# Merge stage with whole accumulators in turn, the modulation inside its units, and pages of V issued by Pool

## What was changed

Three things change together.

1. **Pages of V.** SP loads only K; the loop of Pool, new in phase 3 (`value_pages`), reads the page numbers of V, waits for the same semaphore `spv_half` and issues the same 64 loads on Pool's queue.
2. **Accumulators.** In the merge a gate always goes to `acc(0)` and a branch, whole, to `acc(1)`: gate h, branch, gate f, branch. DVE multiplies a whole branch by its gate in one instruction, and the second product is written over `gate_f`.
3. **Modulation.** `ada_tile` goes. The 9 conditions, padded to 32 columns (`c_wide`, made by Pool when the phase starts), become the weights, and 128 columns of `ada_w` the moving side, in four groups of 32 columns of the PE array. Two of the eight slices are done after each half of a gate (`mod_pair`), so four pairs make the 512 values of a group. ACT copies bank 6 to `mod_cols`, PE transposes that into bank 7, and DVE adds the bias for all four tiles at once. The loads are two slices by 512 columns into two buffers in turn, still 32 of 512 KB.

```diff
@@ SP, phase 3
-            for part in range(2):
-                load_pages(page, sV, cv_v, sv_landed, part)
-            page = page_numbers(1)
-            for part in range(2):
-                sp.wait_ge(sk_tr, 4 * part + 4)
-                load_pages(page, sK, ck_v, sk_landed, part)
-            with sp.Fori(1, NB - 1) as b:
+            with sp.Fori(0, NB - 1) as b:
                 page = page_numbers(b + 1)
                 for part in range(2):
                     sp.wait_ge(sk_tr, 8 * b + (4 * part + 4))
                     past_waits(sp, "sp")
                     load_pages(page, sK, ck_v, sk_landed, part)
-                page = page_numbers(b)
-                for part in range(2):
-                    sp.wait_ge(spv_half, 2 * b + (part - 1))
-                    past_waits(sp, "sp")
-                    load_pages(page, sV, cv_v, sv_landed, part)
...
@@ Pool, phase 3
+            def value_pages(b, after=None):
+                page = [pool.value_load(pages[0:1, bass.ds(b * NPG + t, 1)], min_val=0, max_val=NPHYS - 1)
+                        for t in range(NPG)]
+                for t in range(NPG):
+                    if after and t % 4 == 0:
+                        pool.wait_ge(spv_half, 2 * b + (t // 4 - 1))
+                        past_waits(pool, "pool")
+                    pool.dma_start(sV[:, t, :], cv_v[bass.ds(page[t], 1), :, :].rearrange("a p n -> p (a n)"))\
+                        .then_inc(sv_landed[t // 4], 16)
+            value_pages(0)
+            with pool.Fori(1, NB) as b:
+                value_pages(b, after=True)
@@ Pool, phase 5
             load_br(0, 0)
             load_br(1, 1)
+            pool.memset(c_wide, 0.0)
+            pool.drain()
+            pool.tensor_copy(c_wide[:, :, 0:NC], c_act[:, :].rearrange("p (c k) -> p k c", k=KD)).then_inc(c_spread, 1)
+            for i in range(4 * KD):
+                if i >= 2:
+                    pool.wait_ge(ada_used, KD + i - 1)
+                k, at = 2 * (i % 4), P * NM1 + 512 * (i // 4)
+                pool.dma_start(ada_rest[i % 2], ada_v[:, k:k + 2, at:at + 512]).then_inc(ada_rest_landed[i % 2], 16)
+                d = (i - 5) // 4
+                if i % 4 == 1 and 0 <= d < KD - 2:
+                    pool.wait_ge(br_ready, 2 * d + 2)
+                    load_br(d + 2, d % 2)
@@ ACT, phase 5
-                        ACTIVATE(dst, acc(slot), ACT.Sigmoid).then_inc(acc_read, 1)
+                        ACTIVATE(dst, acc(0), ACT.Sigmoid).then_inc(acc_read, 1)
+                    act.wait_ge(ada_used, 8 * it + (KD + 4 * dd + 4))
+                    act.wait_ge(mod_tr, 2 * it + dd + 1)
+                    ACTIVATE(mod_cols, bank(6, 0, P), ACT.Copy).then_inc(mod_copied, 1)
                     act.wait_ge(br_added, 2 * it + dd + 1)
@@ DVE, phase 5
                     lo(U_MG, 4, it, 2 * dd + 1)
                     lo(U_MG, 4, it, 2 * dd + 2)
+                    for j, (out, gate) in enumerate(((dst, gate_h), (gate_f, gate_f))):
+                        dve.wait_ge(acc_read, 4 * it + (U_MG + 2 * dd + j + 1))
+                        dve.wait_ge(br_ready, 4 * it + (2 * dd + j + 1))
+                        v.tensor_mul(out, acc(1), gate).then_inc(br_read, 1)
                     dve.drain()
-                    v.tensor_add(dst, dst, br_tmp)
+                    v.tensor_add(dst, dst, gate_f)
                     dve.drain().then_inc(br_added, 1)
+                    at = 8 * it + (NM1 + 4 * dd)
+                    dve.wait_ge(mod_tr, 2 * it + dd + 2)
+                    v.tensor_tensor(mod[:, bass.ds(at, 4), :], ..., ALU.add).then_inc(mod_added, 1)
@@ PE, phase 5
+            pe.wait_ge(c_spread, 1)
+                    def mod_pair(i):
+                        pe.wait_ge(ada_rest_landed[i % 2], 32 * d + (16 * (i // 2) + 16))
+                        if i == 0:
+                            pe.wait_ge(mod_copied, d + 1)
+                        for k in (2 * i, 2 * i + 1):
+                            for c in range(4):
+                                last = mm(bank(6, 0, P)[32 * c:32 * c + 32, :], c_wide[:, k, :],
+                                          ada_rest[i % 2][:, k % 2, P * c:P * c + P], start=(k == 0), stop=(k == KD - 1))
+                        last.then_inc(ada_used, 1)
+                    def gate(j):
+                        pe.wait_ge(w_lo_ready, n + 1)
+                        pe.wait_ge(w_hi_ready, n + 1)
+                        pe.wait_ge(acc_read, n)
+                        for k in range(KD):
+                            last = channel_tile(slot, 0, k)
+                            if k == KD - 1:
+                                last.then_inc(unit_done, 1)
+                            if k % 4 == 3:
+                                mod_pair(2 * j + k // 4)
+                    def branch(j):
+                        if j == 0:
+                            pe.wait_ge(br_landed[dd], 32 * it + 32)
+                        pe.wait_ge(br_read, 4 * it + (2 * dd + j + 1))
+                        for k in range(4):
+                            for a, b in PIECES:
+                                last = mm(acc(1)[:, a:b], w_br[:, 4 * j + k, :], mix[:, (G, 0)[j] + k, a:b],
+                                          start=(k == 0), stop=(k == 3))
+                        last.then_inc(br_ready, 1)
+                    gate(0)
+                    branch(0)
+                    gate(1)
+                    branch(1)
+                    pe.wait_ge(mod_copied, d + 2)
+                    pe.wait_ge(mod_added, d + 1)
+                    tr(bank(7, 0, P), mod_cols, ident[:, :]).then_inc(mod_tr, 1)
```

More of the change, by code:

```diff
@@ L213, in build_layer @@
         br_landed = [sem("br_landed0"), sem("br_landed1")]
-        br_ready, br_read, br_added, ada_rest_landed, ada_rest_read = map(
-            sem, ("br_ready", "br_read", "br_added", "ada_rest_landed", "ada_rest_read"))
+        br_ready, br_read, br_added, mod_copied, mod_tr, mod_added, c_spread = map(
+            sem, ("br_ready", "br_read", "br_added", "mod_copied", "mod_tr", "mod_added", "c_spread"))
+        ada_rest_landed = [sem("ada_rest_landed0"), sem("ada_rest_landed1")]
         ss_tr, ms_ready, rstd_ready, rb_ready, rb_copied, x1_ready, x1_stored, xT_ready = map(
@@ L341, in build_layer @@
         br_raw = [cut(KD * T, 1024), cut(KD * T + 1024, 1024)]
-        ada_raw = cut(KD * T + 2048 + 3 * T, 1024)
-        gate_h, gate_f, br_tmp = (cut(KD * T + 2048 + T * i, T) for i in range(3))
+        gate_h, gate_f = (cut(KD * T + 2048 + T * i, T) for i in range(2))
+        mod_cols = cut(KD * T + 2048 + 2 * T, P)
+        ada_rest = [cut(KD * T + 2048 + 3 * T + 1024 * i, 2, 512) for i in range(2)]
+        c_wide = cut(KD * T + 4096 + 3 * T, KD, 32)
         yT = cut(0, KD, T)
@@ L1327, in _ @@
             phase_end(dve, "dve", 4)
+            dve.sem_inc(mod_added, 1)
+            dve.sem_inc(br_read, 1)
             with dve.Fori(0, KD // 2) as it:
@@ L1811, in _ @@
                     d = 2 * it + dd
-                    def ada_tile(m, gate_after):
-                        pe.wait_ge(ada_rest_landed, 64 * d + (16 * m + 16))
-                        pe.wait_ge(*gate_after)
-                        w = ada_raw.rearrange("p (k n) -> p k n", n=P)
-                        for k in range(KD):
-                            last = mm(bank((6, 7, 7, 7)[m], 0, NC), w[:, k, :], c_cols[:, k, :], start=(k == 0),
-                                      stop=(k == KD - 1))
-                        last.then_inc(ada_used, 1)
@@ L1822, in branch @@
-                    def branch(first):
-                        for i in range(first, first + 3):
-                            a, b = PIECES[i % 3]
-                            if i in (0, 1):
-                                pe.wait_ge(ada_rest_read, 4 * d + i + 1)
-                            elif i == 4:
-                                pe.wait_ge(ada_rest_read, 4 * d + 3)
-                            else:
-                                pe.wait_ge(br_read, 6 * d + {2: 1, 3: 3, 5: 4}[i])
-                            for k in range(4):
-                                kw = k if i < 3 else HH + k
-                                km = G + k if i < 3 else k
-                                last = mm(bank(BR_BANK[i], 0, b - a), w_br[:, kw, :], mix[:, km, a:b], start=(k == 0),
-                                          stop=(k == 3))
-                            last.then_inc(br_ready, 1)
```

40 lines of the change are left out of this document (7 added, 33 removed).

## The program it belongs to

```python
def layer(x, c, ...):
    mod = silu(c) @ ada_w + ada_b                      # 6 x 1024 values for each of the 9 conditions
    sh1, sc1, gt1, sh2, sc2, gt2 = split(mod, 6)
    h = rmsnorm(x, n1_pre) * (1 + sc1) + sh1
    y = token_mixer(h)
    x = x + gt1 * rmsnorm(y, n1_post)
    h = rmsnorm(x, n2_pre) * (1 + sc2) + sh2
    return x + gt2 * rmsnorm(square(relu(h @ w_up)) @ w_down, n2_post)

def token_mixer(h):
    hq, hf, hi, hg, fq, fk, fv, ff, mg = split(h @ w_in)   # mg: 2 x 1024 gates
    o_h = hgrn(...)                                    # 4 heads of 128: recurrent branch
    o_f = softmax_attention(...)                       # 8 heads of 64; a sample also attends to 1024 cached rows,
                                                       # which lie in 8 pages named by page_table
    g_h, g_f = split(sigmoid(mg))
    return (g_h * (o_h @ w_br_h) + g_f * (o_f @ w_br_f)) @ w_out
```

## The kernel as it stood

| what | value |
|---|---|
| median of 3 runs | 2245.48 us (2239.95 to 2260.92) |
| profiled execution, its own time | 2241.75 us |
| span of its trace | 2240.3 us |
| mean granted clock of TensorE | 0.949 |
| busy PE, DVE, ACT, POOL | 90%, 33%, 29%, 17% |

### Profiler output for the unedited kernel

The page is one execution under the profiler, slowest core; times in us unless marked ns, Lnnn a source line. Parts: engine busy times, 40 slices in busy tenths (PEclk is TensorE's granted clock), DMA queues, the critical chain, the costliest instruction groups (busy, mean ns, idle before and its releaser), DMA issues.

```text
span 2240.3 us, 33191 instructions
## 1 busy us (share of the span) xinstructions
PE 2025.3 (90%) x12934; PEld 1727.4 (77%) x12934; DVE 746.0 (33%) x1048; ACT 638.7 (29%) x874; POOL 372.7 (17%) x341
## 2 busy tenths in 40 slices
PE   5898996767999998999999996799999999999995
PEld 2776785545787786878888795699999999999994
DVE  3634334432535542111111315522222222322244
ACT  6544434222332332011010222322222322222232
POOL 2312102000102112011010224121302113031100
PEclk9999999888999999999999996899999999999996
DMA  7101102665111022223221312011111111111122
GB/s 260 48 21 40 39 20 64 216 209 167 29 50 46 19 58 68 76 75 89 70 84 57 118 46 90 19 48 47 38 46 47 45 39 47 47 37 47 47 99 80
DMA packets 148746, 156.35 MB, mean 70 GB/s; under 512 B 9361, under 2 KB 120626, under 8 KB 147522
## 3 DMA queue, kind: packets, MB, share of 16 engines
q1 hardware_dynamic: 133472, 109.37, 15.9%
q0 software_dynamic: 12192, 39.11, 5.4%
q10 hardware_dynamic: 3010, 6.90, 0.8%
HBM read 139.58 MB, written 15.76 MB: 69 GB/s over the span
## 4 chain that ended last, share of the span: by engine, by line
PE 39%; issue 36%; DVE 7%; POOL 6%; SPq 3%; POOLq 3%; ACT 3%; DMA 1%; DVEq 1%; PEld 1%; ACTq 0%; PEldq 0%
PE psum L267 23%; POOL work L703 6%; PE psum L1835 5%; PE psum L1818 2%; PE psum L1592 2%; SPq L423 2%; POOLq L681 2%; SPq L419 2%; DVE work L1293 1%; PE psum L1605 1%; DVE nmax L1135 1%; ACT work L828 1%; DVE work L1382 1%; PE psum L1667 1%; ACT work L839 1%
## 5 line engine op out<-in xcount | busy, mean ns | idle before, releaser
L267 PE MATMUL psum<-h_hi,w_hi 128*128 128x288 f32 (+1 forms) x2016 | 457.1, 336 | 30.2 <-DVEq L1429 12.6
L267 PE MATMUL psum<-h_lo,w_hi 128*128 128x288 f32 (+1 forms) x2016 | 450.3, 332 | 0.0
L267 PE MATMUL psum<-h_hi,w_lo 128*128 128x288 f32 (+1 forms) x2016 | 449.4, 332 | 0.0
L267 PEld LDWEIGHTS psum<-h_hi,w_hi 128*128 128x128 f32 x2016 | 310.1, 192 | 68.2 <-issue 33.5
L267 PEld LDWEIGHTS psum<-h_lo,w_hi 128*128 128x128 f32 x2016 | 310.7, 191 | 30.8
L267 PEld LDWEIGHTS psum<-h_hi,w_lo 128*128 128x128 f32 x2016 | 309.6, 191 | 30.6
L254 DVE TENSOR_TENSOR w_lo<-w_raw,w_hi 128x1024 fp32r<-128x1024 f32 x116 | 181.7, 1566 | 372.5 <-ACT w_hi L250 364.5
L703 POOL TENSOR_TENSOR work<-work 128x1088 f32<-128x1088 f32 x56 | 142.4, 2543 | 509.0 <-ACTq L974 509.0
L1923 PE MATMUL psum<-u_hi,w_lo 128*128 128x288 f32 (+1 forms) x768 | 168.7, 328 | 0.0
L1923 PE MATMUL psum<-u_hi,w_hi 128*128 128x288 f32 (+1 forms) x768 | 168.7, 328 | 0.0
L1923 PE MATMUL psum<-u_lo,w_hi 128*128 128x288 f32 (+1 forms) x768 | 168.7, 328 | 0.0
(11 more groups left out here) (321 smaller groups left out, 2096.0 us busy)
## 6 DMA issues: line engine op xcount, KB each, us to landing
w_raw<-in_w_in SPq DMA_DIRECT2D x44, 512.0 KB, 3.8
work<-in_cache_k SPq DMA_DIRECT2D x64, 256.0 KB, 4.0
work<-in_cache_v SPq DMA_DIRECT2D x64, 256.0 KB, 4.2
work<-in_ada_w POOLq DMA_DIRECT2D x32, 512.0 KB, 4.5
w_raw<-in_w_mlp_up SPq DMA_DIRECT2D x32, 512.0 KB, 4.1
w_raw<-in_w_mlp_down SPq DMA_DIRECT2D x32, 512.0 KB, 3.4
work<-in_ada_w SPq DMA_DIRECT2D x8, 1024.0 KB, 16.0
out<-work POOLq DMA_DIRECT2D x12, 512.0 KB, 3.5
```

The source lines that it names most:

```text
L267: last = nc.tensor.matmul(out[:, a:b], w, m[:, k, a:b], start=(k == 0 and w is wh and m is h_hi), stop=(k == KD - 1 and w is wl))
```

## Expected

SP's issues and page-number reads were taken to bound the samples, PE's own work the merge. From the profiled 2241.75 us, 33.6 (samples) and 48 (merge) off gave 2160.2; 3.7 added for the median made 2164, range 2144 to 2188.

## Measured

Faster: a run takes 3.0% less time than it did.

The changed kernel takes 2177.78 us (median of 4 runs, 2170.35 to 2187.21), against 2242.72 (4 runs, 2238.58 to 2260.92) before: a ratio of 0.9704, 95% interval 0.9668 to 0.974. The forecast was 2164 within 2144 to 2188. The profiled execution has 2177.14 us and a span of 2175.6; that of before had 2241.75 and 2240.3. So 64.7 us of span are gone, where the sum had 81.6.

A forecast was written before the change was run, and what follows sets the result against it.

The forecast's parts named there:

- Turns of the samples: Samples, second sample's keys to last's: five turns at 13.5 us (12.7 to 15) after one of 13.31; saves 28.0 us.
- a full share would be 329 GB/s: Samples: transfer limit from 214 GB/s at a share of 0.65, giving 12.7 us for a turn's 4.19 MB.
- The rival that the transfers bind: Samples: transfers hold turns at 17 us, the phase saves 15 instead of 34, time 2182; chance 0.15.
- K ahead of the second sample: Samples, before the second sample's keys: PE's wait of 1.57 us goes, as SP no longer issues V before K.
- V of the last sample: Samples, behind the last turn: of 5.4 us of waits for V, 4 go (at least 3.4).
- The groups: Merge: a group falls from 48.23 to 41.5 us, seven save 47; the first group saves 5.
- 23.86: Merge: time in us of a group's two gates, kept unchanged in the forecast's sum for a group.
- A second loss of 0.2 us a pair: Merge modulation: array mode changes drain the engine; a second such loss would make the phase save 6 us less.
- The late start: Merge start: PE waits for the spread conditioning columns behind Pool's four branch loads; 4.1 us lost.
- The 1 us "for which no row stands (0 to 2)": Merge start: Pool's memset, drain and small copy after its four branch loads, taken at 1 us.
- The hand-overs: Merge: accumulator releases stay hidden behind other PE work, costed at nothing; rival has them exposed, 2308, chance 0.03.
- the low clock at the groups' ends: Merge: half clock costing 3.1 us at a group's end was expected to go with the wait and 9-column tile.

The follow-up runs named there:

- nine columns there: Changed kernel with modulation products turned back to whole weight loads and 9 moving columns, in the same places inside the gates: 2203.89 us, a group 45.76 us.
- the turns at 5.77 MB: Changed kernel with added transfers in every sample turn, to room that nothing reads, making 5.77 MB instead of 4.19: 2185.25 us, turns of 13.9 us.
- the run with the later release: Changed kernel with each gate's sigmoid done nine times, so ACT gives the accumulator back some 10.5 us behind the gate instead of 1.1: 2222.16 us.

## Afterwards

### Why the prediction was right, and where its sum was off

The mechanisms were those that happened; the sum by the profiled executions was 16.9 us too good, and its terms say where.

**Turns of the samples: +4.1.** SP's sixteen reads and issues did hold the turn, and giving eight of each back to Pool left PE as the bound. Forecast 28.0 us, measured 108.78 - 76.69 = 32.1. That SP was the bound shows in its waits: none before, 10.1 us now. The mis-sized step is the transfers' limit: "a full share would be 329 GB/s" divided a rate by a busy share. It is 411, so there was no second limit near PE's, and 13.5 us was too much; PE's 12.68 was the right end of the range. The rival that the transfers bind fell for the same reason, although the share of 0.94 in the new turns looks like it. The rule of the Trainium skill cited there ("Trainium Kernel Development and Optimization", section "Key Constraints": one set of 16 engines for all queues) sets the turns at 5.77 MB and not at 4.19.

**K ahead of the second sample: -3.1.** I let 1.57 us go because SP no longer issues V before K; from the first keys to the second sample's it was 15.5 us (392.1 to 407.62) and is 17.0. Before, SP issued that V at 392.02 and the K from 400.32; now Pool issues the V from 400.35 and SP the K from 401.53, both at once, and the wait is 3.10. Taking the V away from that moment takes the wait away.

**V of the last sample: -3.7.** I let 4 us go; keys of the last sample to phase 4 took 28.52 us (516.40 to 544.92) and now take 28.19. This wait never was SP's: the last pages have one buffer, free when the product before is done, and in the last turn no keys stand between (before, PE began that product at 528.09 and SP issued the first of these pages at 529.38). Other room for the pages removed it, a faster queue could not.

**The groups: -2.7, and -1.6 in the first.** Seven groups save 337.6 - 293.2 = 44.4 us for 47, the first 48.6 - 45.2 = 3.4 for 5. The term that was mis-sized is the gates: "23.86" took twice a gate of 11.93 us that nothing broke, and two gates now take 24.93, 1.07 more. 0.30 of it is the choice of the row, since six of the eight second gates took 12.08. 0.42 comes with the new place, also with nine columns there: that a gate broken in the middle costs more was put at nothing. The last 0.35 belongs to the pairs, 0.09 each, so a pair costs 0.57 + 0.09 = 0.66 us, and the forecast's 0.65 was right. In their own rows the four pairs are 0.3 under the forecast, the branches 0.16, the transpose 0.28, which gave most of it back. A second loss of 0.2 us a pair, which I worked out by the rule of the Trainium skill ("TensorEngine Tiling (Array Packing)", section "Tiling Modes": a change of mode drains the engine) and didn't take, doesn't show. Sixteen narrow products at the long run's 0.031 us are 0.49, so 0.17 is left for the two changes of a pair, near the 0.2 that the row of the prediction gave.

**The late start: -4.0.** Forecast 4.1, measured 8.1 by the stage; 7.6 of it by PE against Pool's first load. The 1 us "for which no row stands (0 to 2)" was a drain of 3.15 and its neighbours: the bound of 2 us was wrong, as I saw no reason why a drain should depend on what was issued ahead of it.

**Not of the change: -6.0** in the two untouched stretches, inside what they vary from kernel to kernel.

4.1 - 3.1 - 3.7 - 2.7 - 1.6 - 4.0 - 6.0 = -17.0. The hand-overs cost nothing, as forecast, and the run with the later release shows that the cover is what made it so; the low clock at the groups' ends went with the wait and the tile there, as forecast, and stayed away with nine columns too. Which of the two had brought it stays open: nine columns without a wait leave the clock at 1.00, and waits of 2.4 us without them at 0.99.

The time alone would not have told this. 2177.78 lies nearer to the 2182 of the rival in which the transfers bind than to the forecast of 2164, and only the turns, 12.78 us and not 17, decide between them. Some luck is in it too: the gain of 4.1 from turns priced too dear made up for a part of the terms that were too good, and the median lies 0.6 us above the profiled execution where I had added 3.7, so that 16.9 became 13.8.

### What to carry to other kernels

When a queue that issues loads is the bound, count its register reads beside its issues, and move whole pairs of them to an idle engine. A wait at the first or last turn of such a loop has its own cause (two streams that begin together, a buffer with no work between its uses): it doesn't go with the loop's bound, but other room or a later start removes it. And whatever Pool must hand to another engine at a phase's start goes ahead of its loads, or into the phase before.

### What the runs showed of the hardware

- A drain on Pool takes 0.16 us behind a memset, but 3.15 to 3.81 us, in seven kernels, where four loads were issued just ahead of the memset.
- A busy share of the DMA engines near 1 isn't their limit: 0.94 at 330 GB/s and 1.04 at 411 GB/s, with the same kind of pages. At the second they stood between 403 and 423 GB/s in every 2 us.
- A pair of narrow products in the middle of a gate shows as 0.64 us in its own row, takes 0.57 from start to start and costs 0.66. What stands in the whole products around it is mostly the price of breaking a gate, 0.42 us for two gates, which nine-column tiles pay as well.
- Pages of K land 6.1 us after their issue with two queues at work and 4.0 before, and PE waits less.
- Reading a page number into a register costs 0.6 us on Pool (4.82 for eight) and some 0.67 on SP, more than issuing a 256 KB load there (4.28 / 8 = 0.54).
